# An encoder block on eight cores: small steps re-placed among the weight chunks and moved to other engines, four w_high buffers, one ring slot less

## The diff under test

The order of the 228 chunks stays. What changes:

- **Buffers.** N_HIGH goes from 3 to 4. The buffer of the gates (16 KB a partition) is gone; the gates live in the first 8 KB of the two halves of the key/value buffer once chunk 24 is used. The ring has 6 slots of its own instead of 5, but the two slots in the gates buffer are gone, the slot in the buffer v_tok serves to chunk 12 and one in the attention buffer from chunk 0 (once the squares there are summed) to chunk 26, and the key/value buffer gives 6 slots instead of 8. In the feed-forward part a slot comes free 16 chunks after it was filled instead of 17; in chunks 29 to 35 it is 6 or 7 instead of 5 or 7, and from chunk 38 to 74 it is 8, 10 and 12 instead of 9, 11 and 13.
- **The norm of all tokens.** Instead of squares and sums over the transposed input, x is loaded a second time by rows, in four transfers of 1024 KB (`load_xtok`), and ACT squares each with a row sum (`x_square`, one instruction of 128x2048 each). L624 and L1498 are gone, and `kv_low_of` waits for no square.
- **Around the k chunks.** kv_highs and kv_low_of stand behind the split of chunks 2, 6, 11 and 16, two or three chunks ahead of the k chunk; kv_x is loaded earlier.
- **Keys.** Squares of 128x128 with a row sum and the scaling are on ACT (16 and 16 instructions), the gain of the norm is folded into the rotary table (POOL, ahead of time), the rotation is on DVE (two times six instructions), and the keys are turned behind chunks 26 and 28 instead of 31 to 34.
- **Queries.** 8 squares with a sum on ACT, the rotation on DVE ahead of the norm, turned behind chunk 31 instead of 36.
- **Convolution and LayerNorm.** The 16 DVE steps of the convolution stand in groups (behind chunks 16, 21, 26, 31 and 36); the bias, the square and the gain of the LayerNorm go to ACT, its subtraction and scaling to DVE.
- **Softmax.** The scaling of the probabilities goes from DVE to ACT.
- **Gates.** The sum of the two gated products (POOL, L710) is made in PE by two accumulating turns.
- **The taps of dwconv3** go from six POOL instructions of 128x256 a round to twelve of 128x64 on DVE.

```diff
-N_HIGH = 3
-N_RING = 5
+N_HIGH = 4
+N_RING = 6
...
+CONV_AT = (16, 16, 21, 21, 21, 21, 26, 26, 31, 31, 31, 36, 36, 36, 36, 36)
+KV_AT = (2, 6, 11, 16)
+X_SQUARE_AT = (6, 11, 16, 17)
+X_LOAD_AFTER = (4, 7, 14, 16)
...
+            def x_square(t):
+                act.wait_ge(xtok_loaded[t], 16)
+                if t == 0:
+                    act.wait_ge(loc_squared, KQ)
+                act.activation(x_tok[t % 2][:, :], x_tok[t % 2][:, :], ACT.Square,
+                               accum_out=x_ss[:, t:t + 1]).then_inc(x_squared, 1)
...
+            def k_squares(n):
+                act.wait_ge(k_evacuated, 2 * n + 2)
+                for t in range(2 * n, 2 * n + 2):
+                    for h in range(KV_HEADS):
+                        u = KV_HEADS * t + h
+                        act.activation(k_sq[:, u, :], k_tok[:, t, HD * h:HD * h + HD], ACT.Square,
+                                       accum_out=k_ss[:, u:u + 1]).then_inc(k_squared, 1)
...
             def kv_low_of(k):
                 dve.wait_ge(kv_high_ready, k + 1)
-                dve.wait_ge(x_squared, k + 1)
...
+            def rotate(x0, x1, factors, temps):
+                a, b, d = temps
+                dve.tensor_tensor(a, x0, factors[0], ALU.mult)
+                dve.tensor_tensor(b, x1, factors[1], ALU.mult)
+                step(dve.tensor_tensor(d, x0, factors[2], ALU.mult))
+                dve.tensor_tensor(x0, a, b, ALU.subtract)
+                step(dve.tensor_tensor(x1, x1, factors[3], ALU.mult))
+                return dve.tensor_tensor(x1, x1, d, ALU.add)
...
             def turn_k(h):
-                pe.wait_ge(k_roped, TT)
-                pe.wait_ge(q_evacuated, 2)
+                pe.wait_ge(k_roped, 2)
+                pe.wait_ge(c_stored, 8)
...
+            def ffn_taps(r):
+                dve.wait_ge(fnear_stored, 2 * r + 2)
...
+                for k, before in ((1, 0), (0, 1), (2, 2)):
+                    for f in range(KQ):
...
+                            ins = dve.tensor_scalar(out, near, w, col("ffn_b", KQ * r + f), ALU.mult, ALU.add)
...
+                            ins = dve.scalar_tensor_tensor(out=out, in0=near, scalar=w, in1=out, op0=ALU.mult,
+                                                           op1=ALU.add)
```

More of the change, by code:

```diff
@@ L219 @@
 PROD_FREE = max(c for c in range(MIX_C) if RING_SLOT[c] == PROD_SLOT) + 1
+ATT_FREE = max(c for c in range(MIX_C) if RING_SLOT[c] == ATT_SLOT) + 1
 assert RING_SLOT[FIN_C] not in RING_SLOT[FIN_C + 1:]
@@ L302, in build @@
         m_low = at("m_low", [KD, MIX], F32R, r_loc + KD * MIX * 4)
-        x_sq = at("x_sq", [2, SEQ], F32, r_k)
-        x_acc = at("x_acc", [SEQ], F32, r_k + 2 * SEQ * 4)
+        x_tok = [at(f"x_tok{b}", [D], F32, (r_k, r_kt)[b]) for b in range(2)]
         k_tok = at("k_tok", [TT, ATTN_KV], F32, r_k)
@@ L358, in build @@
         mask = tiny("mask", 1)
+        x_ss = tiny("x_ss", TT)
         x_ms = tiny("x_ms", TT + 1)
@@ new lines, in k_squares, with k_norms @@
+            def k_squares(n):
[5 more added lines that the diff above has]
+                                       accum_out=k_ss[:, u:u + 1]).then_inc(k_squared, 1)
+            def k_norms():
+                act.wait_ge(k_rstd_ready, 1)
+                for t in range(TT):
+                    for h in range(KV_HEADS):
+                        part = k_tok[:, t, HD * h:HD * h + HD]
+                        act.activation(part, part, ACT.Copy,
+                                       scale=k_rstd[:, KV_HEADS * t + h:KV_HEADS * t + h + 1]).then_inc(k_normed, 1)
@@ new lines, in q_squares, with conv_bias @@
+            def q_squares():
+                act.wait_ge(q_evacuated, 2)
+                act.wait_ge(chunk_used, ATT_FREE)
+                for h in range(HEADS):
+                    act.activation(q_sq[0:MIX, h, :], q_tok[0:MIX, HD * h:HD * h + HD], ACT.Square,
+                                   accum_out=q_ss[0:MIX, h:h + 1]).then_inc(q_squared, 1)
+            def conv_bias(b):
+                for tile in range(4 * b, 4 * b + 4):
+                    act.wait_ge(conv_summed, tile + 1)
+                    act.activation(conv[:, tile, :], conv[:, tile, :], ACT.Identity,
+                                   bias=col("conv_b", tile)).then_inc(conv_ready, 1)
@@ L879, in _ @@
             act.wait_ge(gain_loaded, 16)
-            for i, (kind, n, q) in enumerate(ORDER):
-                if kind == "k":
-                    kv_highs(q)
+            for i in range(MIX_C):
                 split(i)
```

463 lines of the change are left out of this document (225 added, 238 removed).

## What the kernel has to compute

```
h = RMSNorm(x);  z = h @ W_in + b_in        # columns: q | k | v | GLU | gates
A = attention(rope(norm(q)), rope(norm(k)), v) @ W_attn_o      # 8 query heads, 4 key heads
C = swish(LayerNorm(dwconv31(u * sigmoid(ug)))) @ W_conv_o
x = x + (sigmoid(g_A) * A + sigmoid(g_C) * C) @ W_out
x = x + W_down(silu(dwconv3(h2 @ W_gate)) * (h2 @ W_val)),  h2 = RMSNorm(x)
y = RMSNorm_final(x)
```

## The kernel as it stood

| | before |
|---|---|
| median of 3 runs | 862.54 us (861.34 to 862.98) |
| the profiled execution | 861.97 us |
| its span on the slowest core (core 3) | 860.2 us |
| spans of the 8 cores | 852.8 to 860.2 us |
| busy in the span: PE, DVE, ACT, POOL | 84%, 77%, 61%, 32% |
| transferred | 249.50 MB, mean 290 GB/s |

### Its profile

The page is one execution under the profiler, slowest core; times in us unless marked ns, Lnnn a source line. Parts: engine busy times, 40 slices in busy tenths (PEclk is TensorE's granted clock), DMA queues, the critical chain, the costliest instruction groups (busy, mean ns, idle before and its releaser), DMA issues.

```text
span 860.2 us, 7966 instructions; the slowest of 8 cores (852.8 to 860.2 us)
## 1 busy us (share of the span) xinstructions
PE 719.9 (84%) x3062; PEld 477.5 (56%) x3062; DVE 662.1 (77%) x418; ACT 524.8 (61%) x465; POOL 277.4 (32%) x158
## 2 busy tenths in 40 slices
PE   3595785877999999999999899898797987878865
PEld 2374563654676566655565556564565655545543
DVE  4646469689864888889899779787887877778775
ACT  5533535223444767867688768567685676666665
POOL 2202102249960203013433552350523505043242
PEclk9787987989999999999999999998999999999997
DMA  8994736249689999999999999999999999999992
GB/s 250 322 338 159 224 103 210 72 125 287 210 261 306 318 327 295 310 337 344 347 336 334 344 339 346 336 344 341 346 334 341 342 346 335 344 341 343 338 275 50
DMA packets 37757, 249.50 MB, mean 290 GB/s; under 512 B 4465, under 2 KB 5299, under 8 KB 8371
## 3 DMA queue, kind: packets, MB, share of 16 engines
q1 hardware_dynamic: 36544, 245.12, 85.9%
q10 hardware_dynamic: 1175, 3.87, 1.6%
HBM read 248.45 MB, written 0.52 MB: 289 GB/s over the span
## 4 chain that ended last, share of the span: by engine, by line
PE 42%; POOL 15%; DVE 14%; DMA 10%; ACT 10%; issue 8%; SPq 1%; DVEq 0%; POOLq 0%; ACTq 0%
DVE w_low L1071 9%; PE bank L1368 9%; PE bank L1369 9%; PE bank L1370 9%; ACT w_high L779 6%; DMA w_raw<-w_up_dram 4%; DMA w_raw<-w_down_dram 4%; PE bank L1396 3%; PE bank L1397 3%; PE bank L1398 3%; POOL f_sum L738 2%; POOL f_sum L736 2%; DMA w_raw<-w_in_dram 2%; POOL f_tap L739 2%; PE bank L1382 2%
## 5 line engine op out<-in xcount | busy, mean ns | idle before, releaser
L1071 DVE TENSOR_TENSOR w_low<-w_raw,w_high 128x2048 fp32r<-128x2048 f32 x223 | 525.9, 2374 | 159.4 <-ACT w_high L779 158.0
L779 ACT ACTIVATE w_high<-w_raw 128x2048 fp32r<-128x2048 f32 x223 | 423.8, 1911 | 199.1 <-PE bank L1370 92.6
L1368 PE MATMUL bank<-w_high,loc_high 128*66 128x512 f32 (+1 forms) x224 | 92.5, 413 | 29.3 <-DVE w_low L1078 14.9
L736 POOL TENSOR_TENSOR f_sum<-f_near,par 128x256 f32<-128x256 f32 x11 | 27.8, 2526 | 238.1 <-ACT f_near L990 238.1
L1368 PE MATMUL bank<-w_high,h_high 128*66 128x512 f32 x176 | 75.6, 430 | 31.8 <-DVE w_low L1071 31.6
L1369 PE MATMUL bank<-w_low,loc_high 128*66 128x512 f32 (+1 forms) x224 | 91.1, 407 | 0.0
L1382 PE MATMUL bank<-w_high,u_pair 128*128 128x512 f32 x176 | 75.4, 428 | 18.7 <-DVE w_low L1071 18.0
L1370 PE MATMUL bank<-w_high,loc_low 128*66 128x512 f32 (+1 forms) x224 | 90.9, 406 | 0.0
L1396 PE MATMUL bank<-w_high,kv_high 128*128 128x512 f32 x128 | 56.4, 441 | 40.6 <-DVE w_low L1071 38.1
L1382 PE MATMUL bank<-w_high,h_pair 128*128 128x512 f32 x176 | 72.9, 414 | 10.9 <-DVE w_low L1071 10.6
L1369 PE MATMUL bank<-w_low,h_high 128*66 128x512 f32 x176 | 74.2, 422 | 0.0
(11 more groups left out here) (190 smaller groups left out, 1044.6 us busy)
## 6 DMA issues: line engine op xcount, KB each, us to landing
w_raw<-w_up_dram SPq DMA_DIRECT2D x88, 1024.0 KB, 33.1
w_raw<-w_in_dram SPq DMA_DIRECT2D x63, 1024.0 KB, 11.9
w_raw<-w_down_dram SPq DMA_DIRECT2D x40, 1024.0 KB, 33.7
w_raw<-w_out_dram SPq DMA_DIRECT2D x16, 1024.0 KB, 19.0
w_raw<-w_attn_o_dram SPq DMA_DIRECT2D x8, 1024.0 KB, 6.6
w_raw<-w_conv_o_dram SPq DMA_DIRECT2D x8, 1024.0 KB, 9.8
kv_x<-xt_all_dram SPq DMA_DIRECT2D x4, 1024.0 KB, 14.3
w_raw<-w_down_dram SPq DMA_DIRECT2D x16, 256.0 KB, 14.5
```

The source lines that it names most:

```text
L736: pool.tensor_tensor(f_sum[:, :, :], f_near[:, :, 1:1 + OWN], tap(1), ALU.mult)
L779: act.activation(high, w_raw[s][:, :], ACT.Copy).then_inc(high_split, 1)
L1071: dve.tensor_tensor(low[:, :], raw[:, :], high, ALU.subtract).then_inc(low_split, 1)
L1368: pe.matmul(ps, high[:, k0 + kk, :], wh, start=start, stop=False)
```

## Measured

New time over old: 0.9505, so faster.

| | before | changed |
|---|---|---|
| median | 862.76 us (861.34 to 905.74) | 821.37 us (816.04 to 833.76) |
| ratio of changed to before | | 0.9505, 95% interval 0.9397 to 0.9613 |
| transferred | 249.50 MB, mean 290 GB/s | 253.71 MB, mean 308 GB/s |
| busy: PE, DVE, ACT, POOL | 84%, 77%, 61%, 32% | 88%, 79%, 66%, 5% |

The median is 821.37 us where 819 was forecast, 0.3% apart. Part of that is luck: the four executions spread over 18 us and the interval of the ratio is some 9 us wide to either side. One thing has to be known ahead: in some executions of any of these kernels one or more pairs of cores run at a lower granted clock for a stretch and mostly end later, as cores 6 and 7 did here from 132 to 291 us, so times and stages are compared on the cores that were not held, and the held ones are named. Rows of the changed kernel without another word are of core 0.

The account below looks back on a forecast made before the run. Bound: the weight stream at 341 GB/s from the attention on, with losses in front where PE is late. Front 41.4 us earlier, less 3.1 for the ring, plus 4.7 at the end: 43.0 less, 819 us (own range 806 to 831, chance 0.60).

Parts of the forecast that it names:

- 1, waits for w_low: Front, 0 to 276 us: PE's 54.0 us of waits for w_low go at first, about 22 us left in the end.
- 2, the clock: Front: PE's lower clock behind its waits goes, 8.0 us at k chunks and 5.9 in 160 to 276 us.
- 4, chunk 4: First k chunk: begins between 35.6 and 39.2 us, 38.5 taken; 5.2 us of idle and 2.0 of clock come back.
- 5, x loads: Front: loading x by rows adds 12.3 us to the stream, fits in its free time, costs 1.0 us at chunk 9.
- 6 and 7, the turns: Key and query chains behind chunks 19 and 28: PE waits 9.0 us for the keys and 6.5 for the queries.
- 8, the convolution at 36: Five convolution steps in a row behind chunk 36, 12 us against four buffers in hand, cost 0.8 us.
- Rival A: Key and query chains cost far more, 20 us for each wait: 843 us; chance 0.24.
- rival B: Key and query chains hide and PE waits for neither, 18.5 us less: 800 us; chance 0.09.
- 10, the ring slot: Gate chunks, behind chunk 39: one ring slot fewer leaves the stream one chunk further back, 3.1 us lost.
- 11, the rounds: Feed-forward rounds: taps as twelve small DVE instructions take 1.8 to 3.3 us a round, hidden by the stream.
- Rivals C and D: C: stream stays held in the front, 873 us, chance 0.05. D: slower compute later returns the gain, about 862, 0.02.
- 12, the last round: Last feed-forward round: ACT's wait for the taps goes, 4.7 us gained, bounds 0 and 8.

Follow-up runs that it names:

- the place alone: Kernel before with only the kv_high, x square and kv_low steps and kv_x loads moved earlier, x_acc kept: 834.4 us, ratio 0.9687.
- the four loads: Changed kernel with four more unused loads of 1 MB in feed-forward rounds 2 to 5: 830.3 us, ratio 0.9661.

## Looking back

### Why the prediction was right, and where it was not

Its front was to end 41.4 us earlier and did by 43.4 to 43.9; the way behind it was to be 1.6 us shorter and is 0.9 longer to 0.2 shorter. The front can be parted into PE's idle and busy time up to the end of chunk 39. The forecast had 31.5 us less idle (54.0 less 22.5) and 9.9 less busy time (items 2 and 3, less what 4 and 9 give back); the means over the cores are 33 us less idle (68.1 to 35.1) and 10 to 11 less busy (206.5 to 196.2 and 195.5). For one core each, 3 of the kernel before and 3 of the changed one, to the end of chunk 39 (columns of rows 2):

```profile
0.00:275.07 275.07, 206.19 (x843) 148.37 (x844) 187.82 (x106) 112.94 (x106) 98.78 (x70) 0.89 0.70 220
0.00:231.37 231.37, 198.15 (x835) 142.72 (x836) 169.18 (x122) 126.05 (x172) 26.80 (x27) 0.94 0.84 276
```

So the mechanism is right in both halves. Step by step:

- **1, waits for w_low.** 54.0 to 22 us forecast, 21.0 measured on core 0, if the turns' waits are counted with it as the sum did. Of the 54.0 only 51.2 were waits for w_low; 2.5 us in the earlier trace rows have no releaser and 0.3 waited for x_ms. Right in the total; by place it was 11.8 at the chunks (8.0 forecast, in items 4, 5 and 8 and the last us of 6) and 9.2 at the turns (14.5). The reason given, ACT's wait for POOL's sum, is shown at the first k chunk, where the place alone does not bring chunk 4 forward, and at the second, where the wait moves with the steps. At the last two the chain cost PE its time only because it stood right ahead of them. The prediction took chain and place together and did not price them apart.
- **2, the clock.** Over 0.95 forecast from 43 us on; 0.95 and 0.98 on core 0, from 0.85 and 0.94, so met at its edge. Its price was sound if it is what the 10 to 11 us less of busy time are, but no run changes the clock alone.
- **4, chunk 4.** 38.5 forecast; 36.3 on average (34.3 to 38.6 over the cores), within the bounds, 2.2 us pessimistic. I had let kv_low run beside POOL's tables; POOL began those at 33.3 us, when kv_low was done. GPSIMD Engine Reference (Specifications) of the Trainium skill, named in the prediction for this, says that GpSimd shares its SBUF interfaces with VectorE and contends with instructions of two SBUF inputs. The trace agrees: 0.68 us a kv_low with POOL idle, 1.79 beside x_acc.
- **5, x loads.** 1.0 forecast; 3 to 5 us for three quarters of them, not settled. A step that failed is "41% of 117 us are free, so it fits in": the free share lay behind 75 us, and the loads go out at 10, 38, 60 and 74 us.
- **6 and 7, the turns.** 9.0 and 6.5 forecast; 5.5 with 0.2 behind it, and 3.7. Same mechanism and order, sizes 3 us too large each (the small slip by which a square of 128 elements is 0.295 us and not 0.305 on the line it names is 0.2 us in 16): the chains took 33.5 us from the end of chunk 19 instead of 37, and 21 from the end of chunk 28 instead of 24.6. Rival A (843 us) and rival B (800) lie on either side of it.
- **8, the convolution at 36.** 0.8 forecast, no wait there. With three buffers it is one of 2.4 us.
- **Not in the sum: the fourth buffer.** It stands in it only as "four buffers in hand". It is worth 8 to 9 us at chunk 39, and it had no line of its own; the front comes out right only because each wait was worked out with four buffers taken for granted.
- **10, the ring slot.** 3.1 forecast; 3.9 behind chunk 39, 2.3 by the ratios. DMA was to be at 1.00 from chunk 39 on; it is 0.97 in 235 to 276 us and 0.95 in 276 to 362, as before, and 1.00 only behind that.
- **11, the rounds.** DMA at 1.00 in 454 to 740 us; the four loads show that nothing else binds there. The taps take 0.28 to 0.31 us each on VectorE, 3.5 us a round, just above the 1.8 to 3.3 forecast, and the stream hides it. Rivals C and D are out.
- **12, the last round.** 4.7 forecast, 0.6 to 2.2 measured. This is the term of the sum that was wrong. ACT's wait for the taps is real and falls from 4.72 to 2.2 us (for VectorE's taps now), but I took it from before that PE stood 9 us behind the landings, and that on core 3, the core where it was worst: from the last landing to the end it took 15.6 us there and 13.4 on average over the cores, and takes 11.5 in the changed kernel, 1.9 less. With the front 43 us shorter ACT waits for the pieces of the last four chunks themselves (4.0 us on core 1), and 19.8 us for landings where it waits 10.1 us with the taps on GpSimd: the landings fill the place that the taps leave. A bound of 0 was in the prediction, for another reason ("DVE no sooner"). The 19 us behind the last landing in its floor were 15.6 too, which makes the floor 762 us and changes no rival.

The misses cancel, and that is luck. Items 4, 6, 7 and 8 were 9 us too dear in all (2.2, 3.3, 2.8, 0.8), yet the front as a whole ended only 2.0 to 2.5 us earlier than forecast, so some 7 us in it were too cheap. On core 0 of the changed kernel these are three waits, ahead of chunks 5, 7 and 17, for which the sum had 1.0:

```profile
47.02 0.47 PE L1397 MATMUL bank<-w_high,loc_high 128*96 128x512 f32 x1 [1.70 <-DVE w_low L1049]
55.66 0.74 PE L1397 MATMUL bank<-w_high,loc_high 128*96 128x512 f32 x1 [2.84 <-DVE w_low L1049]
105.37 0.47 PE L1397 MATMUL bank<-w_high,loc_high 128*96 128x512 f32 x1 [3.83 <-DVE w_low L1049]
```

The first follows a landing, for which ACT waited 12.0 us. Ahead of the second ACT does kv_high (2.55 us) and the first square of a row block (1.9), ahead of the third VectorE does kv_low (2.7) and two convolution steps (4.6). Item 12 was 2.5 to 4.1 us too generous. The time agrees to 0.3%, its parts to some 9 us.

### What to carry to other kernels

When a stream is the floor, a mean over a stage does not say that a load fits in: look where in the stage it rests, and whether the load is issued before that. A chain across engines at the head of a queue can be cured by removing it or by standing it earlier, and the two overlap: here the place alone brought 26.5 of 43.4 us, and nothing once the chain was gone. Try each alone, and remember at each move which other steps wait for the moved one (ACT stood 9.1 us for one). Price a buffer as you would an instruction, and price a tail only against the stream that the new kernel will have.
